# Where a hybrid diffusion step works out its adaLN modulation: all on TensorE at the start, or mostly as VectorE multiply-and-sum later

## The chip, the cores and the metric

The kernel runs on one core of a Trainium2 chip. The metric is the device time of one execution in microseconds. Before the change three runs gave 5491.04, 5493.92 and 5499.14 us, so the median is 5493.92 us.

## The reference

One inference step of a four-layer backbone on 640 tokens (512 latent, 128 context), model width 1024. Layers 0 and 3 mix tokens by RWKV-7, layer 1 by attention, layer 2 by gated DeltaNet, and each layer ends in a squared-ReLU MLP of width 4096. All is float32. Each layer has six modulation vectors per kind of token, which come from a conditioning vector and a weight of 1024 x 6144 per layer (24 MB in float32):

```python
def modulation(cond, w_mod, b_mod):
    m = jax.nn.silu(cond) @ w_mod + b_mod
    return jnp.split(m[..., None, :], N_MOD, axis=-1)
...
for l in range(DEPTH):
    mp = modulation(c_ctx, w_mod[l], b_mod[l])      # context tokens
    ms = modulation(c, w_mod[l], b_mod[l])          # latent tokens
    h = x * (1 + m[1]) + m[0];  delta = mixer(h)
    x = layer_norm(ALPHA * x + m[2] * delta, ...)
    h = x * (1 + m[4]) + m[3];  delta = squared_relu_mlp(h)
    x = layer_norm(ALPHA * x + m[5] * delta, ...)
```

So `w_mod` is 96 MB in all and is used for two vectors only: one multiplication per weight and vector.

## The kernel before

Features lie on the 128 partitions in 8 blocks (`NB`), tokens along the free dimension. `g.mods` holds the modulation as columns, 48 per layer (6 pieces of 8 blocks) and two kinds of token.

Opening. `start` loads x, constants and biases in one phase and forms silu of the condition. `modulation` then goes through the first 24 of the 48 slabs of `w_mod` (2 MB each, layers 0 and 1): SP loads a slab into a ring of three, TensorE multiplies silu (padded to 32 columns) with it into rows (L266), ScalarE copies the rows out (L279), TensorE turns them into columns with a selection matrix (L254), VectorE adds the bias (L290). `first_modulate` writes h = x * scale + shift in 16 VectorE operations (L302). A barrier stands between phases. After that comes `low_rank` and then `three_projections`.

`three_projections` (layers 0 and 3) multiplies three mixed sources with 12 weight slabs of 1 MB, two units of output per slab. Each float32 product is made of three: ScalarE rounds a slab to an upper part (`upper`, L364), VectorE forms the rest (`rest`, L368), TensorE multiplies upper by upper, upper by rest and rest by upper (L376). The raw slab lies in a ring of two, so SP loads slab n only after `rest(n - 2)`. `lower` (L1286) does the same splitting for a source's eight blocks; at the end of each source (every fourth slab) it follows that source's last unit block by block. In layer 0 alone (`late_mods`) the other 24 slabs of `w_mod` (layers 2 and 3) go through TensorE here, one after each of the 24 units: `mod_columns` (L1200) and `mod_sums` (L1192), with `mods_out` (L1293) on VectorE.

`sublayer_tail` ends each layer: output projection, layer norm, MLP, layer norm. The MLP is four quarters (`quarter`) of eight slabs (`PER`), n = 0 to 3 for the first weight (fc1), n = 4 to 7 for the second (fc2); each slab has four half units `wn` of 24 matmuls (L681). For each slab VectorE does `rest` of the slab two ahead (L905) and then, after each half unit, either `hidden` (fc1: square, round, remainder, L959 to L961) or `join_mlp` (fc2: add the gated product into x, L921). TensorE's half unit `wn` of fc2 waits for the join of four half units before it; the first half unit of fc2 (`wn` 16) needs every `hidden` of its quarter. On SP, `next_slab` (L563) loads slab n + 4 of the MLP only once `rest` of slab n + 2 is done. SP issues in program order: what stands behind a waiting instruction on it waits too. The quarters 1 and 2 are a loop on all engines. `choice` (L964 to L968) is a selection table of 128 x 512 for the layer norm.

Of the kernel before, what the change touches and what calls it, by code (L numbers as in the profile page):

```python
# [23 lines left out]
ACT = mybir.ActivationFunctionType  # L24
# [3 lines left out]
P = 128  # L28
# [153 lines left out]
def start(nc, g):  # L182

    with phase(nc, "loaded", "sig") as s, nc.Block() as block:

        @block.sync
        def _(sp):
            sp.dma_start(g.x[:, :, :], blocks(g.d["x_t"])).then_inc(s["loaded"], 16)
            sp.dma_start(g.const[:, :], g.d["consts"]).then_inc(s["loaded"], 16)
            sp.dma_start(g.vec[:, :], g.d["vectors"]).then_inc(s["loaded"], 16)  # L190
            sp.dma_start(g.bmod[:, :], g.d["b_mod_t"]).then_inc(s["loaded"], 16)
            sp.dma_start(g.cond[:, :, :], g.d["cond_t"]).then_inc(s["loaded"], 16)

        @block.scalar
        def _(act):
            act.wait_ge(s["loaded"], 80)
            nc.scalar.activation(g.silu[:, :, :], g.cond[:, :, :], ACT.Sigmoid).then_inc(s["sig"], 1)

        @block.vector
        def _(dve):  # L200
            dve.wait_ge(s["sig"], 1)
            nc.vector.tensor_tensor(g.silu[:, :, :], g.silu[:, :, :], g.cond[:, :, :], ALU.mult)


NS = 512
MOD_STEPS = 6 * D // NS
MOD_BLOCKS = NS // P
MOD_RING = 3
MOD_LATE = 24
MOD_AHEAD = DEPTH * MOD_STEPS - MOD_LATE  # L210


# [7 lines left out]
def selection_table():  # L220

    t = np.zeros((P, 2), np.float32)
    for cond in range(2):
        t[:, cond] = np.arange(P) % 32 == cond
    return t


def modulation(nc, g, n_slabs):

    slabs = list(range(n_slabs))  # L230
    with buffers(nc) as (sb, banks), phase(
            nc, f"w_loaded:{MOD_RING}", "sel_loaded", "padded", "sums_ready", "rows_ready", "cols_ready", "cols_added") as s:
        ring, rows = sb("mod_ring", MOD_RING, NB, NS), sb("mod_rows", 2, NS)
        silu32, sel = sb("silu32", NB, 32), sb("sel", 2)
        bank = banks(4)
        with nc.Block() as block:

            @block.sync
            def _(sp):
                sp.dma_start(sel[:, :], g.d["mod_sel"]).then_inc(s["sel_loaded"], 16)  # L240
                for n, slab_n in enumerate(slabs):
                    if n >= MOD_RING:
                        sp.wait_ge(s["sums_ready"], n - MOD_RING + 1)
                    sp.dma_start(ring[:, n % MOD_RING].rearrange("p k n -> p (k n)"),
                                 g.d["w_mod"][slab_n]).then_inc(s["w_loaded"][n % MOD_RING], 16)

            @block.tensor
            def _(pe):
                def columns_of(n):
                    pe.wait_ge(s["rows_ready"], n + 1)  # L250
                    if n >= 2:
                        pe.wait_ge(s["cols_added"], n - 1)
                    for m in range(MOD_BLOCKS):
                        last = nc.tensor.matmul(bank[2 + n % 2][:, 2 * m:2 * m + 2], rows[:, n % 2, m * P:(m + 1) * P], sel[:, :],  # L254
                                                start=True, stop=True)
                    last.then_inc(s["cols_ready"], 1)

                pe.wait_ge(s["padded"], 2)
                pe.wait_ge(s["sel_loaded"], 16)
                for n in range(len(slabs)):  # L260
                    pe.wait_ge(s["w_loaded"][n % MOD_RING], 16 * (n // MOD_RING + 1))
                    if n >= 2:
                        pe.wait_ge(s["rows_ready"], n - 1)
                    for k in range(NB):
                        kr = slice(32 * (k % 4), 32 * (k % 4) + 32)
                        last = nc.tensor.matmul(bank[n % 2][kr, :], silu32[:, k, :], ring[:, n % MOD_RING, k, :], start=(k < 4),  # L266
                                                stop=(k >= 4))
                    last.then_inc(s["sums_ready"], 1)
                    if n >= 1:
                        columns_of(n - 1)  # L270
                columns_of(len(slabs) - 1)

            @block.scalar
            def _(act):
                for n in range(len(slabs)):
                    act.wait_ge(s["sums_ready"], n + 1)
                    if n >= 2:
                        act.wait_ge(s["cols_ready"], n - 1)
                    nc.scalar.copy(rows[:, n % 2, :], bank[n % 2][:, :]).then_inc(s["rows_ready"], 1)  # L279

            @block.vector
            def _(dve):
                nc.vector.memset(silu32[:, :, :], 0.0).then_inc(s["padded"], 1)
                dve.wait_ge(s["padded"], 1)
                nc.vector.tensor_copy(silu32[:, :, 0:2], g.silu[:, :, :]).then_inc(s["padded"], 1)
                for n, slab_n in enumerate(slabs):
                    dve.wait_ge(s["cols_ready"], n + 1)
                    here = slice(slab_n * MOD_BLOCKS, (slab_n + 1) * MOD_BLOCKS)
                    for c in range(2):
                        last = nc.vector.tensor_tensor(g.mods[:, here, c:c + 1].rearrange("p n o -> p (n o)"),  # L290
                                                       bank[2 + n % 2][:, c:2 * MOD_BLOCKS:2], g.bmod[:, here], ALU.add)
                    last.then_inc(s["cols_added"], 1)
                dve.wait_ge(s["cols_added"], len(slabs))
                scales_plus_one(nc, g, [(layer, piece) for layer in range(DEPTH // 2) for piece in (1, 4)])
# [13 lines left out]
def first_modulate(nc, g):  # L308
    with phase(nc, "unused"), nc.Block() as block:

        @block.vector
        def _(dve):
            modulate_blocks(dve, nc, g, lambda b: None, mod_at(0, 1), mod_at(0, 0))

# [176 lines left out]
SHARED = 5  # L491
UNITS_H = 2 * NB
# [34 lines left out]

def sublayer_tail(nc, g, wo, w, layer, nxt, load):
# [4 lines left out]
             "rstd_spread", "scaled", "modulated", "gained", "gained_too", "stored"]  # L533
    with buffers(nc) as (sb, banks), phase(nc, *names) as s:
# [7 lines left out]
        warm = sb("warm", 1)  # L542
        bank = banks(8)
# [11 lines left out]
        with nc.Block() as block:  # L555

            @block.sync
            def _(sp):
# [36 lines left out]
            def _(pool):  # L595
# [9 lines left out]
                for sub, pieces in enumerate(into):  # L605
                    if pieces is not None:
                        scale, shift = (g.mods[:, at_:at_ + NB, :] for at_ in pieces)
                        first = col[1 + sub]
                        nc.gpsimd.tensor_tensor(mul[sub][:, :, :], scale, wide(g.vec[:, first:first + NB]), ALU.mult).then_inc(s["next_cols"], 1)
                        nc.gpsimd.tensor_tensor(add[sub][:, :, :], scale, wide(g.vec[:, first + NB:first + 2 * NB]), ALU.mult  # L610
                                                ).then_inc(s["next_cols"], 1)
                        pool.wait_ge(s["next_cols"], 3 * sub + 2)
                        nc.gpsimd.tensor_tensor(add[sub][:, :, :], add[sub][:, :, :], shift, ALU.add).then_inc(s["next_cols"], 1)

            @block.tensor
            def _(pe):
# [17 lines left out]
                def spread_mean(n):  # L634
                    pe.wait_ge(s["chosen"], 2)
# [257 lines left out]
            def _(dve):  # L893
# [70 lines left out]
                nc.vector.memset(choice[:, :, :], 0.0).then_inc(s["chosen"], 1)  # L964
                dve.wait_ge(s["chosen"], 1)
                for j in range(4):
                    last = nc.vector.memset(choice[32 * j:32 * j + 1, j, :], 1.0)
                last.then_inc(s["chosen"], 1)  # L968
# [37 lines left out]
                def quarter(i, first, final):  # L1006
# [9 lines left out]
                    for n in range(2 if first else 0, PER):  # L1016
# [4 lines left out]
                        if n < 4:  # L1021
                            for wn in range(4 * n, 4 * n + 4):
                                hidden(link, i, wn, *order[wn])
                        elif not final:
                            for wn in range(4 * n, 4 * n + 4):
                                join_mlp(i, wn, *order[wn])
                    link.end()
# [28 lines left out]
                quarter(0, True, False)  # L1056
                with dve.Fori(1, LAST) as i:
                    quarter(i, False, False)
                quarter(LAST, False, True)


# [81 lines left out]
def three_projections(nc, g, w, out, mix, late_mods):  # L1143

    SOURCES, SLABS, DEEP, MODS = 3, 4, 2, 1
    N_SLABS, PER_SOURCE = SOURCES * SLABS, 2 * SLABS
    names = SPLIT_SEMS + ["stored:2", "mixed", "mixed_k", "mixed_v", "turn", "block_free", "mod_loaded:1", "sel_loaded", "padded",
                          "mod_sums", "mod_rows", "mod_cols", "mod_added"]
    with buffers(nc) as (sb, banks), phase(nc, *names) as s:
# [3 lines left out]
        bank = banks(8)  # L1153
# [2569 lines left out]
```

## Time and profile before

| what | number |
|---|---|
| median of three runs | 5493.92 us (5491.04 to 5499.14) |
| profiled execution, whole | 5496.56 us |
| its span, first to last instruction | 5494.4 us |
| first DMA issue, L188, SyncE's queue | at 0.73 us of the span, 0.46 us long |
| TensorE busy with matmuls | 4960.9 us (90%) |
| VectorE busy | 2577.2 us (47%) |
| ScalarE busy | 1622.5 us (30%) |
| DMA, mean over the span | 75 GB/s; 394, 183 and 290 GB/s in the first three fortieths |

In the profile's rows PE is TensorE's matmul, PEld its weight load, DVE is VectorE, ACT is ScalarE, POOL is GpSimd, SPq is SyncE's queue of DMA issues. L12 is line 12 of the kernel before. A timeline row gives start, duration, engine, line, operation and tiles; in brackets the idle time of the engine just before it and what ended it. A group row ends in busy us, mean ns of one instruction, and idle time before. A DMA row gives count, KB each and the median us from issue to landing.

### The profile page before, as it was taken

To read this page: it belongs to the slowest core of one execution; us is meant where nothing else is said; L and a number is where in the kernel's file an instruction comes from. 1 tells how busy PE (TensorE), PEld (TensorE's weight loads), DVE (VectorE), ACT (ScalarE), POOL (GpSimd) and SP (SyncE) were. 2 spreads that over 40 slices of the span, in tenths; PEclk is the share of its full clock that TensorE was granted. 3 is DMA by queue.
4 is the path that set the end of the run, shared out by engine and by line. 5 is a ranking of instruction groups with operands and counts; after the bars stand their busy time and mean duration, and the time that the engine had idled before them with its cause. 6 is when DMAs were issued, how large, how long until landed. Compare 5 with 4: busy or idle time off the path is not lost. (4 is left out here: it accounts for less than half of the span.)

```text
span 5494.4 us, 139462 instructions
## 1 busy us (share of the span) xinstructions
PE 4960.9 (90%) x61696; PEld 4544.6 (83%) x61696; DVE 2577.2 (47%) x5300; ACT 1622.5 (30%) x3308; POOL 659.6 (12%) x1169
## 2 busy tenths in 40 slices
PE   6797999979998889999887897999987999979999
PEld 2586888879998778999886786999977888869998
DVE  0524666544443465443215553544462666645444
ACT  1232323232222355211323332511232333324112
POOL 0003334200000000000003221000001433410000
PEclk8898999989999899999998998999998999989999
DMA  9472000021211202211332111222022000012211
GB/s 394 183 290 79 25 27 23 10 86 70 77 69 47 55 2 93 77 69 39 117 103 59 42 37 54 87 77 78 32 101 82 13 27 27 16 52 78 77 69 51
DMA packets 103858, 410.96 MB, mean 75 GB/s; under 512 B 18603, under 2 KB 42539, under 8 KB 73710
## 3 DMA queue, kind: packets, MB, share of 16 engines
q1 hardware_dynamic: 91766, 376.18, 19.7%
q10 hardware_dynamic: 11520, 26.22, 1.2%
q8 instruction: 472, 7.73, 0.6%
q14 instruction: 100, 0.82, 0.0%
HBM read 357.68 MB, written 39.44 MB: 72 GB/s over the span
## 5 line engine op out<-in xcount | busy, mean ns | idle before, releaser
L681 PE MATMUL bank<-src_hi,ring_hi 128*128 128x320 f32 x2560 | 810.3, 317 | 57.2 <-DVE src_lo L911 41.1
L681 PE MATMUL bank<-src_hi,ring_lo 128*128 128x320 f32 x2560 | 796.4, 311 | 1.5 <-issue 1.5
L681 PE MATMUL bank<-src_lo,ring_hi 128*128 128x320 f32 x2560 | 796.5, 311 | 0.0
L681 PE MATMUL bank<-hidden_hi,ring_hi 128*128 128x320 f32 x2048 | 640.8, 313 | 0.0
L681 PE MATMUL bank<-hidden_lo,ring_hi 128*128 128x320 f32 x2048 | 635.2, 310 | 0.0
L681 PE MATMUL bank<-hidden_hi,ring_lo 128*128 128x320 f32 x2048 | 634.3, 310 | 0.0
L681 PEld LDWEIGHTS bank<-src_hi,ring_hi 128*128 128x128 f32 x2560 | 486.1, 190 | 75.8 <-DVE src_lo L911 43.2
L921 DVE SCALAR_TENSOR_TENSOR x<-bank,mods,x 128x192 f32<-128x192 f32 (+2 forms) x480 | 195.2, 436 | 656.3 <-PE bank L681 656.3
L681 PEld LDWEIGHTS bank<-src_lo,ring_hi 128*128 128x128 f32 x2560 | 486.3, 190 | 0.0
L681 PEld LDWEIGHTS bank<-src_hi,ring_lo 128*128 128x128 f32 x2560 | 485.8, 190 | 0.0
L681 PEld LDWEIGHTS bank<-hidden_hi,ring_hi 128*128 128x128 f32 x2048 | 386.8, 189 | 7.6
L376 PE MATMUL bank<-src_hi,ring_hi 128*128 128x320 f32 x1472 | 343.2, 315 | 46.9 <-DVE ring_lo L357 42.1
L681 PEld LDWEIGHTS bank<-hidden_hi,ring_lo 128*128 128x128 f32 x2048 | 385.0, 188 | 0.0
L681 PEld LDWEIGHTS bank<-hidden_lo,ring_hi 128*128 128x128 f32 x2048 | 384.8, 188 | 0.0
L764 ACT CAST ring_hi<-ring 128x2048 fp32r<-128x2048 f32 x128 | 242.3, 1906 | 432.9 <-PE bank L681 421.3
L812 ACT ACTIVATE stage<-bank 128x320 f32<-128x320 f32 x256 | 111.4, 437 | 788.6 <-PE bank L681 778.7
L376 PE MATMUL bank<-src_hi,ring_lo 128*128 128x320 f32 x1472 | 338.4, 311 | 0.0
L376 PE MATMUL bank<-src_lo,ring_hi 128*128 128x320 f32 x1472 | 338.3, 311 | 0.0
L1660 ACT COPY h<-bank 128x256 f32<-128x256 f32 x320 | 119.1, 372 | 716.3 <-DVE h L2076 716.3
L1748 PE MATMUL bank<-h,y 64*64 64x64 f32 x6400 | 267.3, 222 | 62.7 <-DVE y L2059 57.6
L905 DVE TENSOR_TENSOR ring_lo<-ring,ring_hi 128x2048 fp32r<-128x2048 f32 x128 | 292.3, 2287 | 29.5 <-ACT ring_hi L764 29.5
L376 PEld LDWEIGHTS bank<-src_hi,ring_hi 128*128 128x128 f32 x1472 | 247.9, 190 | 70.4 <-issue 63.1
(427 smaller groups left out, 9256.9 us busy)
## 6 DMA issues: line engine op xcount, KB each, us to landing
ring<-w_mlp SPq DMA_DIRECT2D x128, 1024.0 KB, 4.8
mod_ring<-w_mod SPq DMA_DIRECT2D x48, 2048.0 KB, 9.7
ring<-rw_wrkv SPq DMA_DIRECT2D x22, 1024.0 KB, 6.4
rkv<-stage ACTq DMA_DIRECT2D x48, 320.0 KB, 2.2
ring<-dn_win SPq DMA_DIRECT2D x15, 1024.0 KB, 5.0
r_k<-rkv SPq DMA_DIRECT2D x32, 320.0 KB, 3.7
dn_proj<-stage ACTq DMA_DIRECT2D x32, 320.0 KB, 2.2
h<-mixed SPq DMA_DIRECT2D x48, 160.0 KB, 5.3
```

Source lines behind the costliest of these rows:

```text
L376: last = self.nc.tensor.matmul(acc[h][:, 0:HALF], wt[:, n % 2, k, m * P:(m + 1) * P], x[:, k, h * HALF:(h + 1) * HALF], start=first and q ...
L681: last = nc.tensor.matmul(acc[v % 4][:, 0:HALF], wt[:, slot, k, m * P:(m + 1) * P], src[h][k], start=(k == 0 and q == 0), stop=(k == NB - ...
L764: nc.scalar.copy(w_hi[:, n % SLOTS_W], raw[:, n % 2]).then_inc(s["wh_ready"], 1)
L812: nc.scalar.activation(stage[:, wn % 4, :], acc[wn % 4][:, 0:HALF], ACT.Relu).then_inc(s["relu_out"], 1)
L905: nc.vector.tensor_tensor(w_lo[:, n % SLOTS_W], raw[:, n % 2], w_hi[:, n % SLOTS_W].bitcast(F32), ALU.subtract).then_inc(s["wl_ready"], 1)
L921: last = nc.vector.scalar_tensor_tensor(g.x[:, b, xs], source_bank[:, inner], g.mods[:, gate[sub] + b, c:c + 1], g.x[:, b, xs], ALU.mult, ...
L1660: nc.scalar.copy(flat(xx[:, level % 2, 1, :, :]), four(xt_bank)).then_inc(s["xt_copied"], 1)
L1748: last = nc.tensor.matmul(xt_bank[hr, u * C:(u + 1) * C], y[hr, u, :], x[hr, 1, u, :], start=True, stop=True)
```

## The change

The 48 slabs through TensorE go. In their place:

- `opening` replaces `start`, `modulation` and `first_modulate` by one phase. It loads only the first 2048 columns of layer 0's weight (pieces 0 and 1, 8 slabs of 1 MB by input block), multiplies them on TensorE in four column groups, turns the rows once, adds the bias and modulates; x is loaded by block behind the weight, constants behind x. It also stores silu of both conditions as a row to DRAM (`silu_row`).
- The host lays the rest of `w_mod` out turned: an output column's weights along the free dimension. A column for 128 features and one kind of token is then one VectorE multiply-and-sum (`scalar_tensor_tensor` with `accum_out`) of a tile with a silu row that every partition holds.
- `three_projections` of layer 0 does so for layer 0's other 32 column blocks: tiles of 128 x 1024 (512 KB), two operations each, in a ring of two, `BY_SLAB` many after each slab's `rest`. It no longer has TensorE and ScalarE work for the modulation, nor ring loads that wait for it.
- `sublayer_tail` of layers 0 to 2 computes the next layer's 48 columns in two halves of the input dimension: 96 tiles of 128 x 512 (256 KB), two operations each, 3 per fc1 slab and 5 per fc2 slab from slab 2 of quarter 0 to slab 1 of quarter 3, between the half units' VectorE work. On SP the tile loads of slab n stand behind the load of slab n + 4, in a ring of two; the silu rows' second half is loaded at tile 48. The table `choice` serves as the dump of the products and is made again in quarter 3. SP's and VectorE's quarter loops are written out; GpSimd's columns for the next layer's first modulation now wait until the new columns are done.

The diff, cut:

```diff
+def opening(nc, g):
+    FIRST = 2 * NB
+    COLS = FIRST * P
...
+            def _(sp):
+                sp.dma_start(cond[:, :, :], g.d["cond_t"]).then_inc(s["cond_loaded"], 16)
+                for k in range(NB):
+                    sp.dma_start(w[:, k, :], g.d["w_mod_first"][k]).then_inc(s["w_loaded"][k], 16)
+                    if k == 0:
...
+                for b in range(NB):
+                    sp.dma_start(g.x[:, b, :], g.d["x_t"][b]).then_inc(s["x_loaded"][b], 16)
+                sp.dma_start(g.vec[:, :], g.d["vectors"]).then_inc(s["rest_loaded"], 16)
+                sp.dma_start(g.const[:, :], g.d["consts"]).then_inc(s["rest_loaded"], 16)
+                sp.wait_ge(s["row_ready"], 1)
+                sp.dma_start(g.d["silu_row"], row_silu[0:1, :]).then_inc(s["row_stored"], 16)
+                sp.wait_ge(s["row_stored"], 16)
+                sp.wait_ge(s["rest_loaded"], 32)
...
+                for k in range(NB):
+                    pe.wait_ge(s["w_loaded"][k], 16)
+                    for j in range(4):
+                        last = nc.tensor.matmul(sums[32 * j:32 * j + 32, :], silu32[:, k, :], w[:, k, j * NS:(j + 1) * NS],
+                                                start=(k == 0), stop=(k == NB - 1))
...
+                modulate_blocks(dve, nc, g, lambda b: dve.wait_ge(s["x_loaded"][b], 16), mod_at(0, 1), mod_at(0, 0))
...
+def mod_tiles(i, n):
+    by_slab = {(0, 0): 0, (0, 1): 0, (3, 0): 3, (3, 1): 3}
+    count = lambda i, n: by_slab.get((i, n), 0 if i == 3 else 3 if n < 4 else 5)
+    first = sum(count(a, b) for a in range(QUARTERS) for b in range(PER) if (a, b) < (i, n))
+    return range(first, first + count(i, n))
...
-                with sp.Fori(0, QUARTERS) as i:
+                def load_tiles(i, n):
+                    for t in mod_tiles(i, n):
+                        if t == MOD_TILES // 2:
+                            sp.wait_ge(s["tile_used"], t)
+                            load_rows(1)
+                        if t >= 2:
+                            sp.wait_ge(s["tile_used"], t - 1)
+                        sp.dma_start(tile[:, t % 2, :], g.d["w_mod_next"][layer * MOD_TILES + t]).then_inc(s["tile_loaded"][t % 2], 16)
+
+                for n in range(OUT_SLABS):
+                    next_slab(w, 0, n, n + OUT_SLABS - 1)
+                if nxt is not None:
+                    load_rows(0)
+                for i in range(QUARTERS):
                     for n in range(PER):
-                        next_slab(w, i, n, n + OUT_SLABS - 1)
+                        ahead, place = divmod(n + OUT_SLABS, PER)
+                        if i + ahead < QUARTERS:
+                            next_slab(w, i + ahead, place, place + OUT_SLABS - 1)
+                        if nxt is not None:
+                            load_tiles(i, n)
...
+                def columns_of(i, n, part):
+                    product = choice[:, :, :].rearrange("p j m -> p (j m)")
+                    tiles = mod_tiles(i, n) if nxt is not None else ()
+                    for t in tiles[len(tiles) * part // 4:len(tiles) * (part + 1) // 4]:
+                        half, f = divmod(t, MOD_TILES // 2)
+                        dve.wait_ge(s["tile_loaded"][t % 2], 16 * (t // 2 + 1))
...
+                        for c in range(2):
+                            into_ = partial[:, f, c:c + 1] if half else g.mods[:, 6 * NB * (layer + 1) + f, c:c + 1]
+                            last = nc.vector.scalar_tensor_tensor(tile[:, t % 2, :] if c else product, tile[:, t % 2, :], 1.0, silu[:, c, :], ALU.mult, ALU.mult,
+                                                                  accum_out=into_)
+                        last.then_inc(s["tile_used"], 1)
...
                             for wn in range(4 * n, 4 * n + 4):
                                 hidden(link, i, wn, *order[wn])
+                                columns_of(i, n, wn % 4)
                         elif not final:
                             for wn in range(4 * n, 4 * n + 4):
                                 join_mlp(i, wn, *order[wn])
+                                columns_of(i, n, wn % 4)
+                        if final and n == 1:
+                            if nxt is not None:
+                                columns_done()
+                            choose(1)
...
+    BY_SLAB = (1, 1, 3, 2, 4, 4, 4, 2, 4, 4, 3, 0)
+                for n in range(N_SLABS):
+                    if n + 3 < N_SLABS:
+                        ring.load(sp, 0, 0, n + 3)
+                    if late_mods:
+                        load_tiles(n)
...
-                        if late_mods:
-                            if u >= 1:
-                                mod_columns(u - 1)
-                            mod_sums(u)
...
-                    if late_mods and n >= 1:
-                        mods_out(2 * n - 1)
+                    if late_mods:
+                        for t in range(sum(BY_SLAB[:n]), sum(BY_SLAB[:n + 1])):
+                            column(t)
```

## Rows read from the trace of the kernel before

**Rows 1.** Windows, one MLP: PE, PEld, DVE, ACT, POOL busy, clock, DMA.

```profile
5040.00:5422.00 382.00, 382.00 (x2599) 381.93 (x2598) 170.61 (x282) 78.28 (x89) 0.00 (x0) 1.00 0.22 75
```

**Rows 2.** Timeline of the opening: start us, us, engine, line, operation.

```profile
14.52 111.02 SPq L244 DMA_DIRECT2D mod_ring<-w_mod  x24
...
27.03 1.92 PE L266 MATMUL bank<-mod_ring,silu 128*32 128x512 f32 x16 [1.17 <-DMA mod_ring<-w_mod]
...
31.93 2.94 PE L266 MATMUL bank<-mod_ring,silu 128*32 128x512 f32 x16 [1.99 <-DMA mod_ring<-w_mod]
...
36.70 0.23 DVE L290 TENSOR_TENSOR mods<-bank,bmod 128x4 f32<-128x4 f32 x2 [6.50 <-PE bank L254]
...
142.07 5.79 DVE L302 TENSOR_SCALAR h<-x,mods 128x512 f32<-128x512 f32 x16 [1.15 <-PEq L138]
```

**Rows 3.** Timeline of DVE in the projections of layer 0 and layer 3.

```profile
188.31 1.68 DVE L1306 SCALAR_TENSOR_TENSOR src<-xx,vec,h 128x644 f32<-128x644 f32 x2
...
450.39 2.16 DVE L1933 TENSOR_TENSOR low_lo<-low,low_hi 128x1920 fp32r<-128x1920 f32 x1 [2.66 <-ACT low_hi L1652]
...
4029.76 1.68 DVE L1306 SCALAR_TENSOR_TENSOR src<-xx,vec,h 128x644 f32<-128x644 f32 x2
...
4087.63 2.29 DVE L368 TENSOR_TENSOR ring_lo<-ring,ring_hi 128x2048 fp32r<-128x2048 f32 x1 [11.79 <-ACT ring_hi L364]
4093.57 6.79 DVE L1286 TENSOR_TENSOR src_lo<-h,src_hi 128x512 fp32r<-128x512 f32 x16 [3.65 <-ACT src_hi L1249]
...
4217.02 2.16 DVE L1933 TENSOR_TENSOR low_lo<-low,low_hi 128x1920 fp32r<-128x1920 f32 x1 [28.53 <-ACT low_hi L1652]
```

**Rows 4.** Timeline of DVE and SP in the MLP of layer 3.

```profile
5158.13 2.29 DVE L905 TENSOR_TENSOR ring_lo<-ring,ring_hi 128x2048 fp32r<-128x2048 f32 x1 [0.42 <-ACT ring_hi L764]
5160.34 0.48 DVE L959 TENSOR_TENSOR stage<-stage 128x320 f32<-128x320 f32 x1
...
5161.22 0.49 DVE L961 TENSOR_TENSOR hidden_lo<-stage,hidden_hi 128x320 fp32r<-128x320 f32 x1
...
5172.21 2.29 DVE L905 TENSOR_TENSOR ring_lo<-ring,ring_hi 128x2048 fp32r<-128x2048 f32 x1 [0.42 <-ACT ring_hi L764]
...
5191.03 0.68 DVE L921 SCALAR_TENSOR_TENSOR x<-bank,mods,x 128x192 f32<-128x192 f32 x2 [1.99 <-PE bank L681]
5194.57 0.55 DVE L921 SCALAR_TENSOR_TENSOR x<-bank,mods,x 128x320 f32<-128x320 f32 x1 [2.86 <-PE bank L681]
...
5160.59 83.38 SPq L566 DMA_DIRECT2D ring<-w_mlp  x7
```

**Rows 5.** DMA issues of short stretches: count, KB each, median us to landing.

```profile
mod_ring<-w_mod SPq DMA_DIRECT2D x1, 2048.0 KB, 7.6
...
ring<-w_mlp SPq DMA_DIRECT2D x7, 1024.0 KB, 4.8
...
ring<-rw_wo SPq DMA_DIRECT2D x1, 512.0 KB, 3.6
...
xin<-dn_proj SPq DMA_DIRECT2D x1, 256.0 KB, 2.4
...
ring<-rw_wo SPq DMA_DIRECT2D x1, 1024.0 KB, 5.7
h<-mixed SPq DMA_DIRECT2D x1, 160.0 KB, 5.1
```

**Rows 6.** Groups by shape: count, busy us, mean ns of one, idle before.

```profile
L3385 DVE SCALAR_TENSOR_TENSOR q_nat<-xin,cv 128x512 f32<-128x512 f32 x8 | 5.6, 695 | 0.1
...
L3471 DVE SCALAR_TENSOR_TENSOR dm<-dm,table 128x1280 f32<-128x1280 f32 x4 | 5.9, 1484 | 0.0
...
L1104 DVE MEMSET xx<- 128x8 f32 x4 | 0.2, 65 | 1.8 <-PEq L138 1.8
...
L2323 ACT ACTIVATION_READ_ACCUMULATOR probs<-scores,mx,q_scale 128x1 f32 x80 | 16.1, 201 | 0.0
```

**Rows 7.** Windows, PE alone, just after an idle stretch: PE busy (count), clock.

```profile
5029.80:5033.20 3.40, 3.40 (x14) 0.50 0.00 0
```

More of the change, by code:

```diff
@@ L176, in mod_at @@
     return (layer * 6 + piece) * NB
[L182 to L202, printed above, removed]
-NS = 512
[L206 to L210, printed above, removed]
+NS = 512
 def scales_plus_one(nc, g, pieces):
@@ L220, in selection_table @@
 def selection_table():
-    t = np.zeros((P, 2), np.float32)
-    for cond in range(2):
-        t[:, cond] = np.arange(P) % 32 == cond
-    return t
[L228 to L294, printed above, removed]
@@ L297, in modulate_blocks @@
+    t = np.zeros((P, 2 * 4), np.float32)
+    for j in range(4):
+        for cond in range(2):
+            t[32 * j + cond, 2 * j + cond] = 1.0
+    return t
 def modulate_blocks(dve, nc, g, ready, scale, shift, done=None):
@@ L491 @@
 SHARED = 5
+MOD_TILES = 2 * 6 * NB
+MOD_K = D // 2
 UNITS_H = 2 * NB
@@ L542, in sublayer_tail @@
         warm = sb("warm", 1)
+        if nxt is not None:
+            tile, silu, partial = sb("mod_tile", 2, MOD_K), sb("silu_rows", 2, MOD_K), sb("mod_partial", 6 * NB, 2)
         bank = banks(8)
@@ L580, in _, with load_rows @@
                 next_slab(wo, 0, 3, 2)
-                with sp.Fori(0, QUARTERS) as i:
-                    for n in range(PER):
-                        next_slab(w, i, n, n + OUT_SLABS - 1)
+                def load_rows(half):
+                    for c in range(2):
+                        first = c * D + half * MOD_K
+                        sp.dma_start(silu[:, c, :], g.d["silu_row"][:, first:first + MOD_K].to_broadcast([P, MOD_K])
+                                     ).then_inc(s["rows_loaded"], 16)
+                def load_tiles(i, n):
[11 more added lines that the diff above has]
+                for i in range(QUARTERS):
+                    for n in range(PER):
+                        ahead, place = divmod(n + OUT_SLABS, PER)
[3 more added lines that the diff above has]
+                            load_tiles(i, n)
                 if nxt is None:
@@ L962, in hidden, with choose @@
                                             ALU.subtract).then_inc(s["hidden"], 1)
[L964 to L968, printed above, removed]
+                def choose(n):
+                    nc.vector.memset(choice[:, :, :], 0.0).then_inc(s["chosen"], 1)
+                    dve.wait_ge(s["chosen"], 2 * n + 1)
+                    for j in range(4):
+                        last = nc.vector.memset(choice[32 * j:32 * j + 1, j, :], 1.0)
+                    last.then_inc(s["chosen"], 1)
@@ new lines, in columns_done @@
+                def columns_done():
+                    here = slice(6 * NB * (layer + 1), 6 * NB * (layer + 2))
+                    dve.wait_ge(s["tile_used"], MOD_TILES)
+                    nc.vector.tensor_tensor(g.mods[:, here, :], g.mods[:, here, :], partial[:, :, :], ALU.add).then_inc(s["mod_added"], 1)
+                    dve.wait_ge(s["mod_added"], 1)
+                    for c in range(2):
+                        part = g.mods[:, here, c:c + 1].rearrange("p n o -> p (n o)")
+                        last = nc.vector.tensor_tensor(part, part, g.bmod[:, here], ALU.add)
+                    last.then_inc(s["mod_added"], 1)
+                    dve.wait_ge(s["mod_added"], 2)
+                    for piece in (1, 4):
+                        part = g.mods[:, mod_at(layer + 1, piece):mod_at(layer + 1, piece) + NB, :]
+                        last = nc.vector.tensor_scalar_add(part, part, 1.0)
+                    last.then_inc(s["mod_added"], 1)
@@ L1054, in quarter @@
                             last.then_inc(s["gained_too"], 1)
[L1056 to L1059, printed above, removed]
+                for i in range(QUARTERS):
+                    quarter(i, i == 0, i == LAST)
 def chunked(ap):
@@ L1287, in lower, with column, columns_done @@
                     last.then_inc(s["src_ready"], 1)
[L1289 to L1294 removed]
+                def column(t):
+                    dve.wait_ge(s["tile_loaded"][t % 2], 16 * (t // 2 + 1))
+                    if t == 0:
+                        dve.wait_ge(s["row_loaded"], 32)
+                    n = FIRST_COL + t
+                    if t:
+                        dve.wait_ge(s["tile_used"], t)
+                    for c in range(2):
+                        last = nc.vector.scalar_tensor_tensor(tile[:, t % 2, :] if c else product[:, :], tile[:, t % 2, :], 1.0, silu[:, c, :], ALU.mult, ALU.mult,
+                                                              accum_out=g.mods[:, n, c:c + 1])
+                    last.then_inc(s["tile_used"], 1)
+                def columns_done():
+                    here = slice(FIRST_COL, FIRST_COL + TILES)
+                    dve.wait_ge(s["tile_used"], TILES)
+                    for c in range(2):
+                        part = g.mods[:, here, c:c + 1].rearrange("p n o -> p (n o)")
+                        last = nc.vector.tensor_tensor(part, part, g.bmod[:, here], ALU.add)
                     last.then_inc(s["mod_added"], 1)
+                    dve.wait_ge(s["mod_added"], 1)
+                    scales_plus_one(nc, g, [(0, 4)])
                 dve.sem_inc(s["wl_ready"], 2)
[L1298 to L1301 removed]
                 nc.vector.tensor_tensor(turn[:, :], mu_v, mu_k, ALU.subtract).then_inc(s["turn"], 1)
@@ L1325, in _ @@
                                                            ALU.add).then_inc(s["mixed_v"], 1)
-                    if late_mods and n >= 1:
-                        mods_out(2 * n - 1)
+                    if late_mods:
+                        for t in range(sum(BY_SLAB[:n]), sum(BY_SLAB[:n + 1])):
+                            column(t)
                     if n % SLABS == SLABS - 1 and n + 1 < N_SLABS:
@@ L1330, in _ @@
                             lower(n // SLABS + 1, b)
[L1331 to L1332 removed]
                 if late_mods:
[L1334 to L1336 removed]
+                    columns_done()
 STEPS = NCHUNK
@@ L3547, in program @@
         g.h_at = end_of(nc, NB * HW * 4)
-        g.bmod, g.cond, g.silu = sb("bmod", DEPTH * 6 * NB), sb("cond", NB, 2), sb("silu", NB, 2)
-        start(nc, g)
-        modulation(nc, g, MOD_AHEAD)
-        first_modulate(nc, g)
+        g.bmod = sb("bmod", DEPTH * 6 * NB)
+        opening(nc, g)
         for layer in range(layers):
```

149 lines of the change are left out of this document (81 added, 68 removed).

## The prediction

> **What bounds the kernel now.** I read three stages, each in its own view, because the engine that ends last is not the same in them.
>
> First the windows, in the MLP. Over 382 us TensorE's matmuls are busy for 381.9 at full clock, VectorE for 170.6 [rows 1]. So an MLP lasts as long as its matmuls, and VectorE has 211 us free per layer. That is the room that the change wants to use; whether it is usable depends on when data arrive, not on the sum.
>
> Second the timeline of the opening. The slab matmuls wait for DMA each time and start 4.90 us apart (27.03, 31.93) for 2 MB, and the last h is written at 142.07 + 5.79 = 147.86 us [rows 2]. This stage is bound by loading 48 MB, and nothing runs beside it.
>
> Third the two `three_projections`. Layer 0's lasts from 188.31 to 450.39, 262.1 us; layer 3's, the same code without modulation, from 4029.76 to 4217.02, 187.3 us [rows 3]. The difference, 74.8 us, is what the 24 slabs on TensorE cost there. In the bare one VectorE stands idle for 11.79 us ahead of a `rest` that starts a 14.08 us rhythm (the MLP's, two starts of `rest` 14.08 apart [rows 4]), so TensorE bounds it too.
>
> **Opening.** Removed: all of it up to 147.86. New: 8 MB instead of 48. The kernel's first DMA issue is at 0.73 and 0.46 long, so the first weight block, second in the queue, is issued at about 1.2. A lone 2 MB transfer takes 7.6 us [rows 5], of which 4.90 are the rate, so 2.7 us of latency and 2.45 us per MB: block 0 lands at 1.2 + 2.7 + 2.45 = 6.4, block 7 at 6.4 + 7 x 2.45 = 23.5, with small loads between 23.8. From the last slab's first matmul to the bias is 4.8 us in rows 2 (31.93 to 36.70), which includes 16 slab matmuls where the new tail has 4; with the add, the plus-one and their waits I take 5.2, so 29.0. Modulating is 5.79 [rows 2], and x, 2.5 MB behind the weight, lands from 24 to 30 block by block, just ahead of it: 35 us. Storing the silu row hides behind the weight. **-113 us** (-110 if x lands late, -116 if the tail is shorter).
>
> **Projections of layer 0.** Taking TensorE's part out gains 74.8. Against it stand 32 tiles of 128 x 1024, two multiply-and-sums each. Their price: 128 x 512 without a sum takes 0.695 us, 128 x 1280 1.484 [rows 6], so (1.484 - 0.695) / 768 = 1.03 ns per element and 1.22 us for 1024. Consecutive operations overlap: a `rest` of 2.29 is followed after 2.21 [rows 4], 0.08 less, so 1.14 from start to start, 0.615 for 512. The sum has to be written out; no row of VectorE shows that. From below a tiny VectorE operation, 0.065, from above ScalarE's read of its accumulator, 0.201 [rows 6]; I take the middle, 0.13, since neither row is nearer. A tile of 1024 then costs 2 x (1.14 + 0.13) = 2.54, one of 512 2 x (0.615 + 0.13) = 1.49 (1.36 to 1.63).
>
> Rates alone would hide this: 4 tiles, 10.2 us, and a `rest` of 2.3 fit into 14.08. What does not fit is the order on SP. The slab load waits for `rest`, and the tile loads of the slab are issued behind it: the wake-up 0.17 (a `rest` that ends at 5160.42 is followed by SP's issue at 5160.59 [rows 4]), a 1 MB load 4.8 [rows 5], then 512 KB at 2.45 per MB, 1.3: the first tile can be used 6.3 us after `rest`. A third and fourth tile wait until a buffer is used up, 0.17 + 3.6 (512 KB, [rows 5]) less one pair, 1.1 more. A slab with four tiles takes VectorE 2.29 + 6.3 + 4 x 2.54 + 1.1 = 19.8, with three 17.3, with two 13.7, or 20.5 where `lower` with its 6.79 [rows 3] stands behind it. From `rest` 3 to `rest` 11 that is 17.3 + 20.5 + 3 x 19.8 + 20.5 + 2 x 19.8 = 157 against 8 x 14.08 = 113: 45 late. At the beginning VectorE is ahead of need by its idle 11.79 less some 2 for the `upper` that must precede it (an estimate by `rest`'s 2.29 for as many elements): 9.8, so 35 are lost. **-40 us** (-33 to -45).
>
> **MLP of layers 0 to 2.** Here TensorE's work is unchanged, so this part can only cost. Per slab VectorE now has `rest` 2.29, then idle until the first tile lands. The nearest row is an `h<-mixed` of 160 KB issued 0.4 us behind a 1 MB slab: it lands 5.1 later, though a 256 KB load alone takes 2.4 [rows 5]. So the tile waits for the slab: 0.17 + 0.4 + 5.1 = 5.67 us after `rest`. The rest of an fc1 slab: three pairs and, between them, two `hidden` at 1.37 (5160.34 to the end of the third operation, 5161.71, overlap taken off [rows 4]); the first two `hidden` fit under the wait. 2.29 + 5.67 + 3 x 1.49 + 2 x 1.36 = 15.2 against 14.08: +1.1. An fc2 slab: five pairs, three joins at 0.55 to 0.68 [rows 4] and about 0.6 of waits for reissued tiles: 2.29 + 5.67 + 5 x 1.5 + 1.7 + 0.6 = 17.8 against 4 x 3.54 = 14.16 (5191.03 to 5194.57, [rows 4]): +3.6. Who waits for that: TensorE's fourth half unit on needs the join, the slab two ahead its `rest`, and the next slab's load waits for that `rest`. So VectorE becomes the path, through 12 fc2 slabs and 8 fc1 slabs: 12 x 3.6 + 8 x 1.1 = 52. About 10 come back: a join may lag three half units (10.6) before TensorE notices, and in quarter 3 VectorE, without tiles, catches up. That leaves 42 per layer, **+126 us** for three. Ends: with pairs of 1.36, 33 per layer (100); a tile 0.3 earlier or later, 20 x 0.3 = 6 per layer. TensorE falls to half clock after an idle stretch (14 matmuls in 3.4 us at granted clock 0.50, where 24 fit [rows 7], 1.5 us lost each time), but while VectorE is the path this is not added.
>
> The edits with one answer: the waits of tile loads hold back only later tiles on SP, since the next slab's load stands behind a later `rest` anyhow; the columns' final add and the new `choice` table, some 2.5 us, lie in quarter 3 where VectorE has 7 us per slab to spare; GpSimd's wait for the columns has six slabs of room before the layer norm.
>
> **Sum.** -113 - 40 + 126 = -27. Against the profiled execution, 5496.6, that is 5470; the median of the runs is 2.6 lower: **5467 us**. All ends on one side: -116 - 45 + 82 = -79, 5415; on the other, with a dearer pair (next part), -110 - 33 + 204 = +61, 5555.
>
> **Rivals.** (1) The cover holds: a tile is not queued behind the slab but lands about 2.5 us after its own issue, as the lone 256 KB does. fc1 slabs then take 12.6, under 14.08, fc2 slabs 15.1; the MLPs cost some 5 us in all, the projections gain 57: -165, 5329 us. For it: the DMA engines are busy 22% there [rows 1]. Against it: `h<-mixed`, which had the same room and waited [rows 5]. I give it 0.07.
>
> (2) Slower: VectorE's read of the sum waits until the multiplication has left the pipeline (no overlap, 0.695) and then costs as on ScalarE, 0.201: the pair is 1.79, an fc2 slab 19.3, a layer 62, the MLPs +186, the projections -36: +37, 5531 us. Over these 0.30 us of the pair the sum moves by 64, so the change is slower from a pair of 1.49 + 0.30 x 27/64 = 1.62 on, the top of my bounds. I give it 0.18.
>
> (3) The multiply-and-sum runs at half rate. Without a sum two float32 operands from SBUF run at 1.03 ns per element [rows 6], as the plain subtraction of 2048 in 2.29 does [rows 4]; with one no row shows it. If its elements cost twice as much, the pair of 512 is 2.54, an fc1 slab 18.3, an fc2 slab 22.4: 122 per layer, 366; in the projections the pair is 4.66 and 86 are lost where 75 are gained: +264, 5758 us. I give it 0.06. This is what the Trainium skill states, "Vector Engine (DVE) Microarchitecture Reference", section "7. Points that are easy to get wrong": a scalar-tensor-tensor with two SBUF sources that are not bf16 halves its throughput, since both read ports are taken and none is left for the accumulator's readback. By that rule the operation without a sum should already lag the subtraction, if both its tensors count, and the trace does not show it; of the one with a sum, which that reason names, no row here tells.
>
> **How the numbers follow.** The forecast's path has 0.69; its own spread runs from -79 to about +11, and 0.16 of it lies within 0.2% (11 us) of before, which is about what a measurement can tell from no change. So faster is 0.53 + 0.07 = 0.60, same 0.16, slower 0.18 + 0.06 = 0.24. The range, 5395 to 5550, takes in the bounds of the first and second case, with 20 us below for more of the lag made up; it leaves rivals 1 and 3 out.
>
> **What would show it.** The first `rest` of the projections 113 us earlier; layer 0's projections near 222 us. In the MLPs of layers 0 to 2 `rest` to `rest` 15.2 (fc1) and 17.8 (fc2), VectorE idle some 5 us per slab with a tile's DMA as releaser, TensorE idle with a join as releaser, and layer 3's MLP unchanged. The read of the sum has its own price in the groups: over 0.19 makes rival 2. If tiles land 3 us or less after `rest`, rival 1; if the multiply-and-sum of 512 takes over 1.1 us, rival 3.

## The result, and the profile after

| | before | after |
|---|---|---|
| median | 5495.7 us (with a fourth run) | 5430.6 us (5426.7 to 5432.0) |
| ratio, 95% interval | | 0.988 [0.986, 0.990] |
| span of the profiled execution | 5494.4 us | 5430.2 us |
| end of the opening (last h written) | 147.9 | 34.6 |
| layer 0's `three_projections` | 262.1 | 221.2 |
| MLP of layers 0, 1, 2 (first to last `rest`) | 421.1, 421.1, 424.1 | 450.9, 455.6, 452.2 |
| MLP of layer 3 | 421.1 | 419.5 |

The change is faster by 65 us (1.2%), where 27 by the sum, 29 from this median, were forecast. The time lies inside the stated range, but the gain is more than twice the forecast one: all three terms have the sign that was said, and one of them was too large. From the spans: -113.2 (opening) - 40.8 (projections) + 92.4 (three MLPs) = -61.6; the MLP of layer 3 gives -1.6, and -1.0 lies spread over the rest, together -64.2. Against the forecast's -113, -40 and +126, only the last is off.

The opening, in the timeline (start us, us, engine, line, operation): the last weight block is in and its matmuls start at 24.9, the bias is added at 28.0, and the modulation that ended at 147.9 [rows 2] ends at 28.85 + 5.79.

```profile
24.90 1.06 PE L247 MATMUL bank<-mod_slabs,silu 128*32 128x512 f32 x8 [0.58 <-DMA mod_slabs<-w_mod_first]
...
27.96 0.64 DVE L278 TENSOR_TENSOR mods<-bank,bmod 128x4 f32<-128x4 f32 x8 [17.51 <-PE bank L253]
...
28.85 5.79 DVE L204 TENSOR_SCALAR h<-x,mods 128x512 f32<-128x512 f32 x16
```

The projections, VectorE's timeline: the first and last rows answer to [rows 3]; between them stand the `rest` rows of two slabs with four tiles, and one for which SP has no slab left to load (from 258.04).

```profile
74.83 1.68 DVE L1328 SCALAR_TENSOR_TENSOR src<-xx,vec,h 128x644 f32<-128x644 f32 x2
...
175.80 2.28 DVE L334 TENSOR_TENSOR ring_lo<-ring,ring_hi 128x2048 fp32r<-128x2048 f32 x1
184.87 1.23 DVE L1309 SCALAR_TENSOR_TENSOR mod_product<-mod_tile,silu_rows 128x1024 f32<-128x1024 f32 x1 [6.78 <-DMA mod_tile<-w_mod]
...
196.51 2.29 DVE L334 TENSOR_TENSOR ring_lo<-ring,ring_hi 128x2048 fp32r<-128x2048 f32 x1
206.22 1.23 DVE L1309 SCALAR_TENSOR_TENSOR mod_product<-mod_tile,silu_rows 128x1024 f32<-128x1024 f32 x1 [7.43 <-DMA mod_tile<-w_mod]
...
258.04 2.29 DVE L334 TENSOR_TENSOR ring_lo<-ring,ring_hi 128x2048 fp32r<-128x2048 f32 x1
260.24 1.22 DVE L1309 SCALAR_TENSOR_TENSOR mod_product<-mod_tile,silu_rows 128x1024 f32<-128x1024 f32 x1
...
271.64 2.29 DVE L334 TENSOR_TENSOR ring_lo<-ring,ring_hi 128x2048 fp32r<-128x2048 f32 x1
...
296.07 2.16 DVE L1952 TENSOR_TENSOR low_lo<-low,low_hi 128x1920 fp32r<-128x1920 f32 x1 [13.09 <-ACT low_hi L1671]
```

A slab with four tiles takes 175.80 to 196.51 = 20.7 us, and of that VectorE stands idle for 6.8 behind `rest`. Once no slab load stands ahead of the tiles, the same work takes 13.6 (258.04 to 271.64) and the first tile follows at once.

An fc2 slab of layer 0's MLP, VectorE's timeline (it answers to the lower half of [rows 4]):

```profile
1278.27 2.29 DVE L910 TENSOR_TENSOR ring_lo<-ring,ring_hi 128x2048 fp32r<-128x2048 f32 x1
1280.47 0.55 DVE L926 SCALAR_TENSOR_TENSOR x<-bank,mods,x 128x320 f32<-128x320 f32 x1
1285.99 0.69 DVE L988 SCALAR_TENSOR_TENSOR choice<-mod_tile,silu_rows 128x512 f32<-128x512 f32 x1 [4.98 <-DMA mod_tile<-w_mod_next]
...
1289.89 0.69 DVE L988 SCALAR_TENSOR_TENSOR choice<-mod_tile,silu_rows 128x512 f32<-128x512 f32 x1 [0.31 <-DMA mod_tile<-w_mod_next]
...
1295.08 2.29 DVE L910 TENSOR_TENSOR ring_lo<-ring,ring_hi 128x2048 fp32r<-128x2048 f32 x1
```

From `rest` to `rest` it is 16.8 us (17.0 is the median of the 36 fc2 slabs with five tiles), where TensorE needs 14.16: VectorE is the path, idle for 4.98 us ahead of the first tile, with that tile's DMA as releaser. The DMA issues of the same slab, first the two tiles directly behind the slab load, then the three reissued ones (count, KB each, median us to landing), answer to [rows 5]:

```profile
ring<-w_mlp SPq DMA_DIRECT2D x1, 1024.0 KB, 4.6
mod_tile<-w_mod_next SPq DMA_DIRECT2D x2, 256.0 KB, 5.1
...
mod_tile<-w_mod_next SPq DMA_DIRECT2D x3, 256.0 KB, 2.6
```

A tile behind the slab takes 5.1, a reissued one, with no slab load ahead of it, 2.6. And the price of the multiply-and-sum, in the timeline of the first tile of layer 0's MLP:

```profile
1131.42 0.69 DVE L988 SCALAR_TENSOR_TENSOR choice<-mod_tile,silu_rows 128x512 f32<-128x512 f32 x1 [2.42 <-DMA mod_tile<-w_mod_next]
1132.03 0.08 DVE L988 DVE_READ_ACCUMULATOR choice<-mod_tile,silu_rows 128x1 f32 x1
1132.03 0.69 DVE L988 SCALAR_TENSOR_TENSOR mod_tile<-mod_tile,silu_rows 128x512 f32<-128x512 f32 x1
1132.65 0.08 DVE L988 DVE_READ_ACCUMULATOR mod_tile<-mod_tile,silu_rows 128x1 f32 x1
1132.65 0.48 DVE L964 TENSOR_TENSOR stage<-stage 128x320 f32<-128x320 f32 x1
```

The sum is read by an instruction of its own, 0.08 us long, but the next multiplication starts at the same moment (1132.03): from start to start 0.61 and 0.62 us, so a pair costs 1.23 us and not 1.49.

### The profile page after: what moved, and what is told of

Its sections match the earlier page's. It is cut to its first block and busy times, and to the rows that moved or that the text cites. A ratio compares the mean times of both kernels' runs of the same rounds, so it can differ in the third digit from the quotient of the medians.

```text
span 5430.2 us, 137928 instructions
## 1 busy us (share of the span) xinstructions
PE 4834.4 (89%) x60616; PEld 4491.7 (83%) x60616; DVE 2990.6 (55%) x6521; ACT 1598.2 (29%) x3262; POOL 660.2 (12%) x1169
## 3 DMA queue, kind: packets, MB, share of 16 engines
q1 hardware_dynamic: 134074, 380.42, 21.1%
## 5 line engine op out<-in xcount | busy, mean ns | idle before, releaser
L988 DVE SCALAR_TENSOR_TENSOR choice<-mod_tile,silu_rows 128x512 f32<-128x512 f32 x288 | 198.4, 689 | 339.8 <-DMA mod_tile<-w_mod_next 338.9
```

The lines of the kernel that those rows point to most:

```text
L988: last = nc.vector.scalar_tensor_tensor(tile[:, t % 2, :] if c else product, tile[:, t % 2, :], 1.0, silu[:, c, :], ALU.mult, ALU.mult, ac ...
```

## The experiments

The theory after the result (A): VectorE's time per slab is the wait for the first tile behind the slab load, the multiplications, and waits for reissued tiles; what stands over TensorE's time is paid; the read of the sum is free. The rivals differ on which of these is the cost.

**The sums left out.**

```diff
-                            last = nc.vector.scalar_tensor_tensor(..., ALU.mult, ALU.mult,
-                                                                  accum_out=into_)
+                            last = nc.vector.scalar_tensor_tensor(..., ALU.mult, ALU.mult)
...
```

> The changed kernel with the sums left out: the same multiplications write the same tiles, but none has an accumulator to read, and the modulation columns that they gave are set to zero. Theory A (the read of the sum costs VectorE nothing, because the next instruction starts while it is in flight; this is the term that the forecast had at 0.13 us): no change, 5430 us, within 8. Rival B (the read costs 0.13 us as forecast, and it is the tiles' wait that was priced too high): 96 x 2 x 0.13 us per MLP come off VectorE, of which the fc2 slabs give back 10 x 0.13 each; over 12 slabs and three layers 47 us, and 4 in the projections: about 5380 us.

Measured: 5429.8 us, ratio 0.988 [0.987, 0.990], the same as with the sums. The timeline of the same tile, now without reads:

```profile
1132.90 0.69 DVE L988 SCALAR_TENSOR_TENSOR choice<-mod_tile,silu_rows 128x512 f32<-128x512 f32 x1 [2.39 <-DMA mod_tile<-w_mod_next]
1133.51 0.69 DVE L988 SCALAR_TENSOR_TENSOR mod_tile<-mod_tile,silu_rows 128x512 f32<-128x512 f32 x1
1134.11 0.48 DVE L964 TENSOR_TENSOR stage<-stage 128x320 f32<-128x320 f32 x1
```

0.61 and 0.60 from start to start against 0.61 and 0.62: the read costs some 0.01 us. Rival B falls.

**The MLPs without tiles.**

```diff
-                        if nxt is not None:
-                            load_tiles(i, n)
...
-                    tiles = mod_tiles(i, n) if nxt is not None else ()
+                    tiles = ()
```

> The changed kernel without the 96 tiles of each MLP, loads and multiplications both; the modulation of layers 1 to 3 is left out (set to zero). The silu rows, the final add, the new selection table and GpSimd's wait stay. Theory A (the MLPs' whole cost is the tiles' work and waits on VectorE): the MLPs fall back to 421 us each, so 92 us less, 5338 us. Rival C (part of the cost is something else that came with the change, such as the order on SP written out, the table made in quarter 3 or GpSimd's later columns): less than 80 us come back, 5350 us or more.

Measured: 5331.5 us, 0.971 [0.969, 0.972], 99 less than the changed kernel. The MLPs of layers 0 to 2 fall to 419.5, 419.3 and 418.1 us (first to last `rest`), 102 less in all. The window of layer 1's MLP (us, then PE, PEld, DVE, ACT, POOL busy, clock, DMA share, GB/s) is again that of [rows 1]:

```profile
2016.00:2400.00 384.00, 384.00 (x2628) 383.69 (x2627) 173.49 (x296) 78.33 (x89) 0.62 (x3) 1.00 0.21 74
```

So the tiles are the whole cost; nothing else that the change put into `sublayer_tail` adds to the time, and rival C falls. More comes back than the 92 by which the MLPs had grown, since without tiles they are 1.6, 1.8 and 6.0 us shorter than before the change, as layer 3's is too (419.5 for 421.1 in the changed kernel). Why they are shorter stays open.

**Two tiles ahead of the slab load.**

```diff
...
                         ahead, place = divmod(n + OUT_SLABS, PER)
+                        if nxt is not None:
+                            load_tiles(i, n, slice(0, 2))
                         if i + ahead < QUARTERS:
                             next_slab(w, i + ahead, place, place + OUT_SLABS - 1)
                         if nxt is not None:
-                            load_tiles(i, n)
+                            load_tiles(i, n, slice(2, None))
```

> The changed kernel with one change of order on SP in the MLPs: the first two tile loads of slab n are issued before the load of slab n + 4 instead of behind it. Every wait stays. Theory A (an fc2 slab takes 16.9 us because VectorE stands about 5 us after each rest until the first tile has come in behind the slab): the first two tiles are there when rest ends, only the third waits, an fc2 slab needs about 12.8 us of VectorE and hides under TensorE's 14.16; nearly all of the 92 us come back, 5340 to 5355 us. Rival D (the wait is a matter of the DMA engines' share or of VectorE's work, not of the order): the wait moves to the third tile or the slab loads come later in turn, and less than half comes back, 5385 us or more.

Measured: 5328.5 us, 0.970 [0.969, 0.972]: as fast as without any tiles, though all 288 are loaded and multiplied. VectorE's timeline of one fc2 slab, and the window of layer 1's MLP:

```profile
1280.53 2.29 DVE L912 TENSOR_TENSOR ring_lo<-ring,ring_hi 128x2048 fp32r<-128x2048 f32 x1
1282.73 0.54 DVE L928 SCALAR_TENSOR_TENSOR x<-bank,mods,x 128x320 f32<-128x320 f32 x1
1283.19 0.68 DVE L990 SCALAR_TENSOR_TENSOR choice<-mod_tile,silu_rows 128x512 f32<-128x512 f32 x1
...
1287.83 0.55 DVE L928 SCALAR_TENSOR_TENSOR x<-bank,mods,x 128x320 f32<-128x320 f32 x1 [1.53 <-PE bank L688]
1289.82 0.69 DVE L990 SCALAR_TENSOR_TENSOR choice<-mod_tile,silu_rows 128x512 f32<-128x512 f32 x1 [1.44 <-DMA mod_tile<-w_mod_next]
...
2016.00:2400.00 384.00, 384.00 (x2634) 383.38 (x2632) 288.06 (x676) 77.56 (x87) 0.62 (x3) 1.00 0.43 141
```

The first tile is used at once after the join; the third still waits, but only 1.44, and VectorE even waits for TensorE again (1.53). In 23 of the 36 fc2 slabs no tile waits at all. VectorE is busy for 288 of 384 us and TensorE for all of them. Rival D falls: it was the order on SP, not VectorE's work and not the DMA engines, which now move 141 GB/s (131 in the changed kernel's MLP).

**The same order in the projections as well.**

```diff
...
                 for n in range(N_SLABS):
+                    if late_mods:
+                        load_tiles(n, slice(0, 2))
                     if n + 3 < N_SLABS:
                         ring.load(sp, 0, 0, n + 3)
                     if late_mods:
-                        load_tiles(n)
+                        load_tiles(n, slice(2, None))
```

> As the kernel with two tiles ahead in the MLPs, and the same order in the projections of layer 0: the first two tile loads of a slab are issued before the load of the slab three ahead. Theory A (33 to 35 us of the projections' 74.8 are lost to the same wait): four tiles take VectorE 2.2 + 6.3 + 2 x 2.3 = 13.1 us per slab, under 14.08, the projections last 187 to 195 us instead of 221, and the time is 5305 to 5325 us. Rival D: no more than 10 us under the kernel with the order changed in the MLPs alone.

Measured: 5298.5 us, 0.965 [0.963, 0.966], 30 less than with the new order in the MLPs alone and 132 less than the changed kernel. The time is 6.5 us below A's range (5305 to 5325), as the new order in the MLPs alone gave 5328.5 and not A's 5340 to 5355. Layer 0's projections go from 221.2 to 189.2 us; the bare ones of layer 3 took 187.3 [rows 3].

```profile
77.39 1.68 DVE L1332 SCALAR_TENSOR_TENSOR src<-xx,vec,h 128x644 f32<-128x644 f32 x2
...
266.62 2.16 DVE L1956 TENSOR_TENSOR low_lo<-low,low_hi 128x1920 fp32r<-128x1920 f32 x1 [17.66 <-ACT low_hi L1675]
```

This version computes all that the changed kernel does and is 3.5% faster than before the change, where the change alone brings 1.2%.

**The price of the forecast, put in.**

```diff
+PRICE = 68
...
                             last = nc.vector.scalar_tensor_tensor(..., accum_out=into_)
+                            last = nc.vector.tensor_scalar_add(price[:, c, :], g.vec[:, 0:PRICE], 0.0)
...
```

> The changed kernel with the price that the forecast put on the sum: behind each multiply-and-sum, in the MLPs and in the projections, VectorE also adds zero to 128 x 68 numbers, into a buffer that nobody reads, which should take it 0.12 us. A pair of 512 then costs 1.23 + 0.25 = 1.48 us, as in the forecast. Theory A (VectorE is the path in these slabs, so each 0.1 us on it is paid in full): an fc2 slab goes from 16.9 to 18.1, an fc1 slab from 14.0 to 14.7, 12 x 1.2 + 8 x 0.7 = 20 us per layer, 60 in three, and 27 x 0.25 = 7 in the projections: about 5497 us, no faster than the kernel before the change. By the forecast's own sum for this price, which also took 10 us per layer as made up and 0.6 us of waits for reissued tiles: 5467 us. If VectorE were not the path: 5431 us.

Measured: 5483.1 us, 0.998 [0.997, 0.999] of the 5493.4 that the kernel before took beside it, between A's 5497 and the 5467 of the forecast's sum. VectorE's timeline at one tile and the next `rest` rows of the fc2 slab:

```profile
1286.40 2.28 DVE L911 TENSOR_TENSOR ring_lo<-ring,ring_hi 128x2048 fp32r<-128x2048 f32 x1
1288.60 0.54 DVE L927 SCALAR_TENSOR_TENSOR x<-bank,mods,x 128x320 f32<-128x320 f32 x1
1294.16 0.69 DVE L989 SCALAR_TENSOR_TENSOR choice<-mod_tile,silu_rows 128x512 f32<-128x512 f32 x1 [5.01 <-DMA mod_tile<-w_mod_next]
1294.77 0.08 DVE L989 DVE_READ_ACCUMULATOR choice<-mod_tile,silu_rows 128x1 f32 x1
1294.77 0.19 DVE L991 TENSOR_SCALAR price<-vec 128x68 f32<-128x68 f32 x1
1294.88 0.69 DVE L989 SCALAR_TENSOR_TENSOR mod_tile<-mod_tile,silu_rows 128x512 f32<-128x512 f32 x1
...
1303.90 2.28 DVE L911 TENSOR_TENSOR ring_lo<-ring,ring_hi 128x2048 fp32r<-128x2048 f32 x1
```

The added operation takes 0.11 from start to start (1294.77 to 1294.88), so the pair is 1.44, not 1.48. An fc2 slab takes 17.5 here (1286.40 to 1303.90) and 17.82 in the median, 0.86 more than the changed kernel's 16.96 where the pairs alone would make 5 x 0.21 = 1.05: the waits for reissued tiles go from 1.14 to 0.93 per slab. An fc1 slab goes from 14.1 to 14.7. The MLPs grow by 16.6, 14.3 and 15.7 us, the projections by 2.5 (to 223.8). VectorE is the path, as A has it, but not every added 0.1 us is paid.

What matters most: 0.21 us more per pair takes 52 of the change's 65 us away.

**One vector per tile.**

```diff
-                        for c in range(2):
+                        for c in range(1):
...
```

> The changed kernel with one multiply-and-sum per tile in the MLPs instead of two; the modulation of the second kind of token is left out there (set to zero). Loads and waits stay. Theory A (per slab VectorE's time is the wait for the first tile, the multiplications and the waits for reissued tiles, and only what stands over TensorE's 14.16 is paid): an fc2 slab loses 5 x 0.61, but with two buffers a reissued tile still takes 2.6 us from the use of the one before it, so the third and fifth tile come later than VectorE asks and the slab takes about 15.0; 5 to 9 us per layer remain: 5352 to 5366 us. Rival E (only the wait for the first tile and the work count): 13.8 per slab, all hidden, 5338 us. Rival F (the wait for the first tile alone makes the slab late, the multiplications fit anyhow): 5420 to 5430 us.

Measured: 5335.4 us, 0.971 [0.969, 0.973]: the time is rival E's, but the trace is A's with one thing added. Rows of one fc2 slab (from 1280.20) and the starts of the next (1296.77), of the quarter's last fc2 slab (1314.32) and of two fc1 slabs:

```profile
1280.20 2.29 DVE L910 TENSOR_TENSOR ring_lo<-ring,ring_hi 128x2048 fp32r<-128x2048 f32 x1
...
1289.30 0.69 DVE L988 SCALAR_TENSOR_TENSOR choice<-mod_tile,silu_rows 128x512 f32<-128x512 f32 x1 [6.35 <-DMA mod_tile<-w_mod_next]
...
1292.76 0.69 DVE L988 SCALAR_TENSOR_TENSOR choice<-mod_tile,silu_rows 128x512 f32<-128x512 f32 x1 [1.10 <-DMA mod_tile<-w_mod_next]
...
1296.15 0.69 DVE L988 SCALAR_TENSOR_TENSOR choice<-mod_tile,silu_rows 128x512 f32<-128x512 f32 x1 [1.35 <-DMA mod_tile<-w_mod_next]
1296.77 2.29 DVE L910 TENSOR_TENSOR ring_lo<-ring,ring_hi 128x2048 fp32r<-128x2048 f32 x1
...
1314.32 2.29 DVE L910 TENSOR_TENSOR ring_lo<-ring,ring_hi 128x2048 fp32r<-128x2048 f32 x1
1329.44 2.29 DVE L910 TENSOR_TENSOR ring_lo<-ring,ring_hi 128x2048 fp32r<-128x2048 f32 x1
...
1341.67 2.29 DVE L910 TENSOR_TENSOR ring_lo<-ring,ring_hi 128x2048 fp32r<-128x2048 f32 x1
```

The last fc2 slab shown takes 15.1 (1314.32 to 1329.44) and the median is 15.3, close to A's 15.0 and not 13.8, with waits for reissued tiles of over 1 us; the first slab shown takes 16.6, with 6.35 of waiting for its first tile. But the fc1 slab that follows takes 12.2 on VectorE (1329.44 to 1341.67), under TensorE's 14.08, and so do most others: they win the lateness back. Against the kernel before, the `rest` rows of layer 1 are 7 to 9 us late after each quarter's fc2 slabs, and within 1 us of it again after the next four fc1 slabs. What was missing in A is that a late slab costs nothing if the slabs behind it have slack and the lateness stays within what TensorE's waits allow. In the changed kernel the fc1 slabs have none (14.1), so there the lateness stays.

## Why the prediction was wrong, point by point

- **Opening, -113: right** (-113.2; 34.6 us where 35.0 stood). Latency plus rate from the DMA rows and the old tail's rows were enough.
- **Projections, -40: right in sum (-40.8), by errors that cancel.** A pair of 1024 costs 2.30 us from start to start, not 2.54; the first tile came 6.8 to 7.4 after `rest`, not 6.3; the waits for reissued tiles were 1.0 to 2.1, not 1.1 (which the working's own 0.17 + 3.6 - 2.54 makes 1.2); and a tile that was there already started 0.19 after the one before it, a term that the sum did not have. Slabs of four tiles behind a slab load so took 19.9 to 21.1 instead of 19.8. And one slab of four tiles has no slab load ahead of its tiles any more: 13.6 instead of 19.8. From `rest` 3 to `rest` 11 it is 153 us (118.61 to 271.64) where 157 was worked out.
- **The failing step: "The sum has to be written out ... I take the middle, 0.13".** This is the one term of the price of a multiply-and-sum that no row gave. It is 0.01. Both bounds were durations of instructions (0.065 and 0.201), but what a queue of instructions pays is the distance between starts, and this read overlaps the next multiplication. The low bound should have been zero: the working had the same effect in hand, the 0.08 us by which neighbouring operations overlap.
- **What that did to the MLPs, +126 forecast, +92 measured.** With pairs of 1.23 the fc1 slab is at 14.1 in the median, no excess where 1.1 was forecast; the fc2 slab is at 17.0, 2.8 over TensorE instead of 3.6. Per fc2 slab the pairs account for -1.3; the first tile came 5.5 after `rest` instead of 5.67; the waits for reissued tiles were 1.1 instead of 0.6. Over a layer VectorE falls 40, 43 and 37 us behind (52 forecast; 12 x 2.8 = 34 in the fc2 slabs as such, the rest mostly in single slabs of 18 to 20 us, one of them where the silu rows' second half is loaded). In quarter 3 it wins back 10.6, 8.7 and 8.6 (10 forecast): 29.8, 34.5 and 28.1 remain. So the 84 pairs of these slabs, at 0.26 less each, should have taken 22 us off the 42 forecast for each layer, but only 11 came off: the waits and the late slabs that the forecast had too cheap took the other half.
- **The break-even was wrong too.** The forecast had the change slower from a pair of 1.62 on. With a pair of 1.44 only 10 us of gain are left, and 52 us for 0.21 are about 250 us for each us. Carried on in a straight line, an estimate from these two runs, that puts it at about 1.44 + 10 / 250 = 1.48: at the very price that the forecast had taken as likeliest. Two errors, the read too dear and the waits and late slabs too cheap, had partly covered each other. The forecast's slope, 64 us for 0.30, was also too flat by its own count: 84 pairs make 25 us per layer and so 67 in rival 2, not 62.
- **Who waits for VectorE:** the forecast named the joins. They are half of it. TensorE's waits in layer 1's MLP (releaser; us, times, longest), and the window of that MLP:

```profile
PE bank L686 <- DVE x L926: 14.4, 6, 4.1
PE bank L686 <- DVE hidden_lo L966: 14.0, 2, 7.1
...
2046.00:2461.00 415.00, 386.61 (x2589) 384.59 (x2588) 285.74 (x675) 77.87 (x88) 0.62 (x3) 0.98 0.39 131
```

The other half is `hidden`: twice TensorE waits long where fc2 begins and needs every block of its quarter. The waits are 28 of the layer's 34.5 us; TensorE's busy time is 386.6 in this window, where at the rate of [rows 1] 2589 matmuls take 380.5, at a granted clock of 0.98 instead of 1.00. These 6 us are the rest.

- **The rivals.** That a tile is not queued behind the slab is refuted by the 5.1 against 2.6 us of the DMA rows; the order that lets it pass gave what rival 1 promised and more (5298.5 against 5329). The dear read and the half rate are refuted as well: a read costs 0.01 us, and a multiplication of 512 takes 0.689 us with a sum and 0.695 without one [rows 6]. The Trainium skill's rule ("Vector Engine (DVE) Microarchitecture Reference", section "7. Points that are easy to get wrong") is not borne out by this operation, whose two sources are float32 in SBUF.

## What to carry to other kernels

Price an added instruction by the distance between starts, not by its duration, and let the lower bound of an unknown one be zero. When an engine gets work in its idle time, write out the order in which the queue that feeds it waits: here two tile loads moved ahead of one waiting slab load were worth 100 us in the MLPs and 30 in the projections, more than the whole change. A slab over the bound costs only what the slabs behind it can't win back (next to nothing in the run with one vector per tile), so find the ones with slack before adding up excesses.

## What the runs showed of the hardware

The accumulator's read on VectorE is listed with 0.08 us but adds 0.01 from start to start, where ScalarE's is listed with 0.201 [rows 6]. A 128 x 68 operation that is listed with 0.19 us costs 0.11 in a row of others. A 256 KB load issued 0.4 us behind a 1 MB load on the same queue lands 5.1 us after its issue, one with no slab load ahead of it after 2.6.
